# Row gathers three blocks ahead, a third output-row buffer and the spare block last in a mixture-of-experts stage

### What does this kernel compute?

```python
h = h + hier_moe(rms_norm_2(h, norm_ffn_g), ...)

def hier_moe(x, wg, bg, we, be, w_gate, w_up, w_down):
    ...                        # group, then the top 2 of its 8 experts, shares `combine`
    x_pad = xt[tok_pad].reshape(n_blk, 128, D)          # rows gathered by expert
    def expert_block(args):
        xb, e = args
        hb = jax.nn.silu(xb @ w_gate[e]) * (xb @ w_up[e])   # 1024 -> 2 x 256
        return hb @ w_down[e]                               # 256 -> 1024
    y = lax.map(expert_block, (x_pad, blk_expert)).reshape(P, D) * c_pad[:, None]
    return segment_sum(y, tok_pad, T + 1)[:T]               # added to each token's row
```

### What was edited?

GpSimd's loop issues rows_in(b + 3) first, then base(b), then rows_out(b - 1); rows_in(2) is issued ahead of the loop. XB keeps its two buffers, so rows_in(b + 3) waits for turn(b + 1). YB has three buffers, so base(b) waits for the store of block b - 3. The spare block becomes the last (b = NE = 32): its base waits for the store of block 31, and TensorE and VectorE do down(31) and result(31) ahead of the spare block's own gate_up and gated. To make room for the third YB, the two halves of HB become one written in place (silu into HB, then the product over it), so silu(b) waits for the transposes of block b - 2; PICKS gets memory of its own, small tables move into the places of `cols` and `MASKS`, and the routing's scratch moves within the arena.

```diff
@@ -2443,10 +2444,11 @@
         R = [part(20 * T + 256 * k, (NT, NE)) for k in range(3)]
         IDROWS = [part(19 * T + P * k, (P,)) for k in range(6)]
         EARLY = part(19 * T + 768, (NT, NE))
-        PICKS = part(21 * T, (2, NT, NE))
-        PRODUCT = part(21 * T + 512, (2, NT, NE))
+        PICKS = sb("PICKS", [P, 2, NT, NE])
+        PRODUCT = part(21 * T, (2, NT, NE))
...
@@ -2493,9 +2500,9 @@
         XTHI = [rounded("XTHI0", "RA", 7 * T, [P, ND, P]), rounded("XTHI1", "RC", 6 * T, [P, ND, P])]
         XTLO = [rounded("XTLO0", "arena", 24 * T, [P, ND, P]), rounded("XTLO1", "SQUARES", 0, [P, ND, P])]
         XTF = RA[:, 7, :].rearrange("p (k t) -> p k t", k=ND)
-        HB = [part(23 * T + 512 * k, (512,)) for k in range(2)]
+        HB = [part(23 * T + 256 * k, (256,)) for k in range(2)]
         HT = [RC[:, 7, 256 * k:256 * (k + 1)].rearrange("p (k t) -> p k t", k=2) for k in range(2)]
-        YB = [part(20 * T, (T,)), RA[:, 6, :]]
+        YB = [part(20 * T, (T,)), RA[:, 6, :], part(21 * T, (T,))]
...
@@ -2568,13 +2575,11 @@
         s_odone = sem("s_odone")
 
         BATCHES = (0, 3), (3, 6), (6, 8)
-        SPARE = 28
         LISTING = 7
 
         def expert_of(b):
 
-            n = b if b < SPARE else b - 1
-            return n % NGRP * EPG + n // NGRP
+            return b % NGRP * EPG + b // NGRP
 
...
@@ -2599,7 +2604,7 @@
                         sp.wait_ge(s_h2st[1], 16 * NT // 2)
                     else:
                         sp.wait_ge(s_down, b - NRW + 1)
-                    if b == SPARE:
+                    if b == NE:
                         sp.wait_ge(s_blk, 1)
...
@@ -2787,10 +2792,12 @@
                         turn(b + 1)
                     if b == 1:
                         slot_shares(0, NT)
+                    if b == NE:
+                        down(b - 1)
                     gate_up(b)
                     if b == 1:
                         slot_shares(NT, 2 * NT)
-                    if b:
+                    if 0 < b < NE:
                         down(b - 1)
...
@@ -2849,8 +2856,8 @@
                 def silu(b):
                     act.wait_ge(s_gu, b + 1)
                     if b >= 2:
-                        act.wait_ge(s_hb, b - 1)
-                    act.activation(HB[b % 2][:, 256:512], PS[:, 2 + b % 2, 0:256], ACT.Silu).then_inc(s_gact, 1)
+                        act.wait_ge(s_hbt, b - 1)
+                    act.activation(HB[b % 2], PS[:, 2 + b % 2, 0:256], ACT.Silu).then_inc(s_gact, 1)
 
...
@@ -2902,21 +2909,21 @@
                 def rows_in(b):
                     if b >= 2:
                         pool.wait_ge(s_xgt, b - 1)
-                    if b == SPARE:
+                    if b == NE:
                         pool.wait_ge(s_listed, 16)
                     pool.indirect_dma_start(XB[b % 2], None, xn_dram, block_tokens(b),
                                             bounds_check=T - 1, oob_is_err=False).then_inc(s_xland[b % 2], 16)
 
                 def base(b):
-                    if b >= 2:
-                        pool.wait_ge(s_yst[b % 2], 16 * (b // 2))
-                    pool.indirect_dma_start(YB[b % 2], None, out_rows, block_tokens(b),
-                                            bounds_check=T - 1, oob_is_err=False).then_inc(s_base[b % 2], 16)
+                    if b >= 3:
+                        pool.wait_ge(s_yst[b % 3], 16 * (b // 3))
+                    pool.indirect_dma_start(YB[b % 3], None, out_rows, block_tokens(b),
+                                            bounds_check=T - 1, oob_is_err=False).then_inc(s_base[b % 3], 16)
 
                 def rows_out(b):
                     pool.wait_ge(s_yb, b + 1)
-                    pool.indirect_dma_start(out_rows, block_tokens(b), YB[b % 2], None,
-                                            bounds_check=T - 1, oob_is_err=False).then_inc(s_yst[b % 2], 16)
+                    pool.indirect_dma_start(out_rows, block_tokens(b), YB[b % 3], None,
+                                            bounds_check=T - 1, oob_is_err=False).then_inc(s_yst[b % 3], 16)
 
                 pool.wait_ge(s_xzero, 1)
                 pool.wait_ge(s_slots, 1)
@@ -2935,16 +2942,17 @@
                                                 LPAIR[:, u, m, :], None, bounds_check=NOVER * P - 1,
                                                 oob_is_err=False).then_inc(s_listst, 16)
 
+                rows_in(2)
                 for b in range(NS):
-                    if b not in (SPARE, SPARE + 1):
+                    if b + 3 < NS:
+                        rows_in(b + 3)
+                    if b < NE:
                         base(b)
-                    if b + 2 < NS:
-                        rows_in(b + 2)
                     if b:
                         rows_out(b - 1)
-                    if b in (SPARE, SPARE + 1):
-                        pool.wait_ge(s_yst[(b - 1) % 2], 16 * ((b - 1) // 2 + 1))
-                        base(b)
+                    if b == NE:
+                        pool.wait_ge(s_yst[(NE - 1) % 3], 16 * ((NE - 1) // 3 + 1))
+                        base(NE)
                     if b == LISTING:
                         pool.wait_ge(s_listrows, 1)
                     if LISTING <= b < LISTING + NT:
@@ -2953,8 +2961,8 @@
                         pool.wait_ge(s_listst, 16 * 2 * NT)
                         pool.dma_start(LISTI[:], list_dram.rearrange("(b p) o -> p b o", p=P)).then_inc(s_listed, 16)
                 rows_out(NS - 1)
-                for k in range(2):
-                    pool.wait_ge(s_yst[k], 16 * ((NS + 1 - k) // 2))
+                for k in range(3):
...
@@ -3162,9 +3170,7 @@
 
                 def gated(b):
                     dve.wait_ge(s_gact, b + 1)
-                    if b >= 2:
-                        dve.wait_ge(s_hbt, b - 1)
-                    dve.tensor_tensor(HB[b % 2][:, 0:256], HB[b % 2][:, 256:512], PS[:, 2 + b % 2, 256:512],
+                    dve.tensor_tensor(HB[b % 2], HB[b % 2], PS[:, 2 + b % 2, 256:512],
                                       ALU.mult).then_inc(s_hb, 1)
...
@@ -3176,12 +3182,12 @@
 
                 def result(b):
                     dve.wait_ge(s_down, b + 1)
-                    dve.wait_ge(s_base[b % 2], 16 * (b // 2) + 16)
-                    if b == SPARE:
+                    dve.wait_ge(s_base[b % 3], 16 * (b // 3) + 16)
+                    if b == NE:
                         share = LISTI[:, 0, 1:2].bitcast(F32)
                     else:
                         share = CSLOT[:, expert_of(b):expert_of(b) + 1]
-                    dve.scalar_tensor_tensor(YB[b % 2], banks(6), share, YB[b % 2], ALU.mult, ALU.add
+                    dve.scalar_tensor_tensor(YB[b % 3], banks(6), share, YB[b % 3], ALU.mult, ALU.add
                                              ).then_inc(s_yb, 1)
 
...
@@ -3232,10 +3238,12 @@
                         if b == 1:
                             share_rows(NT, 2 * NT)
                         lower(b + 1)
+                    if b == NE:
+                        result(b - 1)
                     gated(b)
                     if b == 1:
                         slot_shares()
-                    if b:
+                    if 0 < b < NE:
                         result(b - 1)
                     hidden(b)
```

More of the change, by code:

```diff
@@ L100, in build @@
         ident, mean, before = square[:, 0, :], square[:, 1, :], square[:, 2, :]
-        cols = sb("cols", [P, ND, NROWS])
+        cols = region("cols", [P, ND, NROWS])
         small = sb("small", [P, 320])
@@ L203, in build @@
         yh_dram = nc.dram_tensor("yh_dram", [ND, P, T], F32).ap()
+        at_byte["MASKS"] = (nc.sbuf_base + 31) // 32 * 32
         MASKS = sb("MASKS", [P, LEVELS + 1, P], U8)
@@ L2445, in build @@
         EARLY = part(19 * T + 768, (NT, NE))
-        PICKS = part(21 * T, (2, NT, NE))
-        PRODUCT = part(21 * T + 512, (2, NT, NE))
+        PICKS = sb("PICKS", [P, 2, NT, NE])
+        PRODUCT = part(21 * T, (2, NT, NE))
+        QUEUED = part(23 * T + HALF, (2, NT, NE))
         SHAREROWS = ([RC[:, 7, HALF + P * k:HALF + P * (k + 1)] for k in range(4)]
-                     + [part(21 * T + 512 + P * k, (P,)) for k in range(4)])
+                     + [part(23 * T + HALF + P * k, (P,)) for k in range(4)])
         WROUTE = part(22 * T, (ND, NGRP + NE))
@@ L2462, in build @@
         GGRP, GGRP2 = (part(22 * T + 960 + 32 * k, (NT, NGRP)) for k in range(2))
-        OFBLOCK = part(21 * T + 512, (NOVER, NE))
+        OFBLOCK = part(23 * T + HALF, (NOVER, NE))
         COUNTED = part(22 * T, (NE,))
@@ L2467, in build, with instead @@
         CHOSEN = [small[:, 216 + 8 * k:224 + 8 * k] for k in range(2)]
[L2468 to L2473, removed]
+        def instead(name, where, floats, shape, dt=F32):
+            return nc.alloc_sbuf_tensor_at(name, shape, dt, offset=at_byte[where] + 4 * floats)
+        ONES = instead("ONES", "MASKS", 0, [P, P])
+        IOTA = instead("IOTA", "MASKS", P, [P, P])
```

(24 more changed lines are left out.)

### Where does the old version spend its time?

The page is one execution under the profiler, slowest core; times in us unless marked ns, Lnnn a source line. Parts: engine busy times, 40 slices in busy tenths (PEclk is TensorE's granted clock), DMA queues, the critical chain, the costliest instruction groups (busy, mean ns, idle before and its releaser), DMA issues. The chain is left out here.

```text
span 2997.6 us, 32183 instructions
## 1 busy us (share of the span) xinstructions
PE 2698.3 (90%) x12208; PEld 2125.7 (71%) x12208; DVE 1621.9 (54%) x2155; ACT 1166.3 (39%) x1710; POOL 339.1 (11%) x288
## 2 busy tenths in 40 slices
PE   7999999999999999999999889999996965666667
PEld 5888888888877877777777889866665854444444
DVE  5788888887333334432433247766664364444444
ACT  4244444344322225444344146645553132233222
POOL 0011011111000000000000002322212011331112
PEclk9999999999999999999999999999998977777879
DMA  3111111111241120211211413243202176555553
GB/s 125 49 43 50 50 50 50 36 50 43 92 161 67 46 85 29 71 50 50 70 56 28 138 43 120 101 141 113 53 23 88 78 313 228 215 208 217 218 216 126
DMA packets 206107, 298.78 MB, mean 100 GB/s; under 512 B 53014, under 2 KB 161111, under 8 KB 193289
## 3 DMA queue, kind: packets, MB, share of 16 engines
q1 hardware_dynamic: 190232, 268.45, 26.1%
q0 software_dynamic: 14864, 25.24, 2.6%
q10 hardware_dynamic: 864, 3.15, 0.3%
HBM read 265.16 MB, written 58.23 MB: 108 GB/s over the span
## 5 line engine op out<-in xcount | busy, mean ns | idle before, releaser
L383 PE MATMUL PS<-UHI,WHI 128*128 128x512 f32 x1008 | 416.0, 413 | 4.1 <-DVE ULO L127 4.1
L383 PE MATMUL PS<-ULO,WHI 128*128 128x512 f32 x1008 | 400.5, 397 | 0.0
L383 PE MATMUL PS<-UHI,WLO 128*128 128x512 f32 x1008 | 400.4, 397 | 0.0
L127 DVE TENSOR_TENSOR WLO<-arena,WHI 128x1024 fp32r<-128x1024 f32 x94 | 115.3, 1227 | 215.2 <-ACT WHI L123 215.0
L383 PEld LDWEIGHTS PS<-UHI,WHI 128*128 128x128 f32 x1008 | 190.6, 189 | 52.4 <-issue 5.5
L383 PEld LDWEIGHTS PS<-ULO,WHI 128*128 128x128 f32 x1008 | 190.7, 189 | 47.6 <-issue 5.5
L383 PEld LDWEIGHTS PS<-UHI,WLO 128*128 128x128 f32 x1008 | 190.3, 189 | 46.4
L2736 PE MATMUL PS<-square,RB 128*128 128x128 f32 x264 | 49.6, 348 | 184.8 <-DMA RB<-xn_dram,SLOTI 170.0
L1485 PE MATMUL PS<-U2HI,WHI 128*128 128x512 f32 x480 | 193.1, 402 | 2.6 <-DVE WLO L127 2.6
L1485 PE MATMUL PS<-U2HI,WLO 128*128 128x512 f32 x480 | 189.6, 395 | 0.0
L1485 PE MATMUL PS<-U2LO,WHI 128*128 128x512 f32 x480 | 189.5, 395 | 0.0
(11 more groups left out here) (464 smaller groups left out, 6237.7 us busy)
## 6 DMA issues: line engine op xcount, KB each, us to landing
arena<-in_w_in SPq DMA_DIRECT2D x88, 512.0 KB, 3.8
arena<-in_w_gate SPq DMA_DIRECT2D x13, 1024.0 KB, 4.8
arena<-in_w_up SPq DMA_DIRECT2D x13, 1024.0 KB, 7.4
arena<-in_w_down SPq DMA_DIRECT2D x13, 1024.0 KB, 11.0
qk_dram<-RA SPq DMA_DIRECT2D x32, 384.0 KB, 2.3
arena<-qk_dram SPq DMA_DIRECT2D x32, 384.0 KB, 4.5
arena<-in_w_out SPq DMA_DIRECT2D x32, 256.0 KB, 2.6
RB<-in_w_gate SPq DMA_DIRECT2D x7, 1024.0 KB, 4.9
```

The costliest lines, as they stand in the source:

```text
L127: return eng.tensor_tensor(dst, src, hi.bitcast(F32), ALU.subtract)
L383: last = pe.matmul(o[:, h * HALF:(h + 1) * HALF], x[:, k, :], y[:, k, h * HALF:(h + 1) * HALF], start=(k == r == 0), stop=(k == ND - 1 and ...
```

### How long did it take before?

| what | value |
| --- | --- |
| time, median of 3 runs | 2997.7 us (2994.4 to 2998.95) |
| the profiled execution | 2999.45 us |
| its span in the profile | 2997.6 us |
| TensorE busy over the span | 2698.3 us (90%) |
| mean granted TensorE clock | 0.95 |
| first to last rows_in (L2907) issued | 2425.1 to 2953.5 us |
| first TensorE transpose of rows (L2736) in the chain, last addition (L3184) | at 2434.63 us, from 2986.11 to 2987.40 us |
| rows_in, issue to landing, min / median / max | 2.6 / 4.8 / 12.3 us |
| TensorE waits in L2736 for rows of xn_dram, 2482 to 2908 us | 156.7 us, 12 times |
| GpSimd waits in L2913 for the store of YB, same stretch | 85.8 us (arena), 31.2 us (RA) |
| DMA in that stretch | 94.22 MB, mean 221 GB/s |

### What did the forecast say?

The prediction took a loop of waits through the buffers, not an engine, to bound the kernel: 33 blocks from 553 to 370 us at 11.2 us each, so 2997.7 - 183 = about 2815 us, range 2783 to 2870 us.

### Did it help?

Change in run time: -6.2%.

| | before | after |
| --- | --- | --- |
| median time | 2998.32 us (4 runs) | 2812.93 us (4 runs, 2808.89 to 2816.76) |
| ratio | | 0.9382, 95% interval 0.9363 to 0.9400 |
| span of the profiled execution | 2997.6 us | 2810.2 us |
| first transpose of rows to the end of the last addition | 2434.6 to 2987.4, 552.8 us | 2432.0 to 2801.1, 369.1 us |
| from there to the end | 10.2 us | 9.1 us |

The kernel is 6.2% faster, 185 us. The expert stage accounts for it: it went from 552.8 to 369.1 us, or from 16.8 to 11.2 us a block. The page after, in its 40 slices (now of 70 us each, in tenths), shows the last stage filled. In the slices that lie wholly in it TensorE stands at 9, its clock at 9, and the DMA engines, which stood at 5 to 6, at 8 to 9.

What follows compares the result with a forecast made beforehand.

Steps and rivals of the forecast that it cites:

- The two prices read from the trace before: Expert stage before the change: 17.7 us a block in the loop, 10.2 us of TensorE for a block whose rows are there.
- The new limit: Expert stage after the change: TensorE at 10.2 us a block or transfers at 11.1 us, taken as 11.2 us.
- With stores and gathers of 9 to 12 us both fit into that slack.: GpSimd's queue: row gather has nearly two blocks to land; base waits for an older store, its rows wanted almost two blocks later.
- The rival: Expert stage: small gathers starve behind unpausing weight transfers, base and spare block late, ending near 3010 us; chance of slower 0.03.
- The clock: TensorE's granted clock, 0.82 while it waits, should rise towards full, which the 10.2 us a block already supposes.
- The spare block and the smaller moves: Stage end: spare block costs little, its store and base gather beside its own matmuls; HB in place and moved tables off the path.

### Why was the prediction right, and the step that missed?

**The main cause.** The 185 us come from a loop of waits that the change opened: a block's store (9.2 us), then in GpSimd's queue the gather of the output rows that waited for it, behind that the gather of the token rows (9.3 us), then TensorE up to the next such store. This took 35.4 us for two blocks, and the stage of 33 blocks 552.8 us; after the change the stage takes 369.1 us. Undoing parts showed that two edits do it together (kernel before on the same chips: 2996.7 to 2999.1 us):

| kernel | time, us |
| --- | --- |
| neither (only the spare block last and the moved tables) | 3006.1 |
| row gathers first and three ahead, two output buffers | 2852.6 |
| third output buffer, old order of issue | 2877.7 |
| both: the change | 2812.9 |

The two are worth 153.5 and 128.4 us alone and 193.2 together. With the third buffer left out, base waited again for the store of the block two before, and the stores ran one behind the other, 13.7 us a block. With the old order put back, the row gather stood again behind the store's issue, and with it behind the addition, 13.3 us a block. Each edit alone opens the loop at one place only, and both together run into the next limit.

**The two prices read from the trace before: 17.7 us a block in the loop, and 10.2 us of TensorE for a block whose rows are there.** Both held. With the loads of the down weights left out from the sixth block on, TensorE ran without a wait at 10.15 us a block and the kernel took 2790.0 us.

**The new limit.** The prediction said that TensorE and the transfers would stand close, took 3.9 MB a block at 352 GB/s, and settled on 11.2 us and 370 us for the stage. The stage took 369.1 us, 11.2 us a block, and the transfers ran at a mean of 354 GB/s. That they, and not TensorE, are the limit was shown from both sides: a third of the gate and up matmuls left out changed nothing (2812.0 us), a third of the weights' bytes left out gained 22.9 us.

Not shown is that it is their rate, as the prediction had it, and not the latency of one gather in a loop. The chain of waits after the change holds the landing of the output-row gather, 17 us, and a share of 0.92 is not full: at full share the same transfers would take 11.1 * 0.92 = 10.2 us a block (an estimate), TensorE's own pace. The run with the output-row gather put ahead of the token-row gather took 2820.3 us, but it does not settle this. The output-row gather then waited for a store, 14 times in 284 us, and was issued no earlier: 3.8 us (median) behind the store ahead of it in the queue, where it was 3.0 us. The token-row gather came 5.3 us behind that store, where it was 1.3 us.

Part of the exact hit is luck. The rate came from one stretch of 49 us at a DMA share of 0.89, and the 11.1 us from it was rounded up by feel. The 369.1 us, too, are not 33 equal blocks: 23 us pass before the first addition starts, and from its start to the start of the last one it is 344.5 us, 10.8 us a block.

**The step that missed: "With stores and gathers of 9 to 12 us both fit into that slack."** The latencies were those of half-loaded DMA engines. At a share of 0.92 the token-row gather took 14.5 us (median), the store 12.6 and the output-row gather 16.5, and the last did not fit: VectorE waited for it 24 times, 81.7 us in all, in the middle 284 us. The token-row gather just fitted (TensorE waited for it 2.0 us in 4 waits). How little slack there is lies in the order of issue. The gather of output rows for block b stands in GpSimd's queue behind the store of block b - 2, which waits for that block's result, so it has two blocks less the 5.1 us from the start of that block's addition to its own issue: 22.3 - 5.1 = 17.2 us in the chain after the change, and 20.4 - 5.1 = 15.3 us had the blocks gone at TensorE's 10.2 us. The prediction gave it "almost two blocks", which is right; what it mis-sized is the latency under load. The time came out all the same because the loop with this latency and the rate that the prediction took give the same pace, 11.1 us a block. The rival, gathers that starve behind weights that never pause, was right in direction: everything landed later. But the gathers shared the engines and did not starve, and the total rate rose from 221 to 354 GB/s.

The Trainium skill says in "DMA: Bandwidth & Descriptors", section "Issuing engines are not separate DMA queues", that DMAs of all engines run on the same 16 DMA engines and interleave. By that rule the trace agrees: with a block's 3 MB of weights coming every 11 us in place of every 18, SyncE's third weight load of a block went from 10.7 to 18.8 us as GpSimd's gathers went from 5.2 to 14.5. The table of the same page of the Trainium skill in "Measured (HBM→SBUF, 128 partitions, SWDGE, issued from GpSimd)" has 425 GB/s for a transfer of 16 MB with a single core at work; the mixed loads, gathers and stores here held 354 GB/s at a DMA share of 0.92, so for this kernel the measured rate is used.

**The clock.** The granted clock, 0.82 in a stretch of the stage before, was 0.98 to 1.00 once TensorE no longer stood idle for 13 us in every second block (156.7 us in 12 waits). The 10.2 us a block, read in a stretch of the kernel before where the granted clock was 1.00, supposed this, and TensorE's chain at 10.15 us bears it out.

**The spare block and the smaller moves.** They were said to cost little and to lie off the path. Alone, with the loop left closed, they made the kernel 7 us slower (3006.1 against 2999.1 us, ratio 1.0028, interval 1.0018 to 1.0038): little, but not nothing. The loss lies in the last five blocks (64.3 us from the 28th addition to the last, for 55.7 before): as the 29th the spare block had broken the slow loop once, and two blocks took 15.5 us each in place of 27.0 and 10.2. That points at the spare block's place and not at the moved tables, but no run moved it alone, and what they cost within the whole change was not measured. At the end of the stage the store of the last expert's block and the spare block's gather of output rows did not show in the chain; TensorE's own matmuls did.

### What carries over to other kernels?

When a queue that issues in order holds both gathers ahead and stores behind, look at what each entry stands behind as well as at what it waits for. Here a spare buffer without the new order left 65 us on the table, and the new order without the buffer 40 us. Price the state after an opened loop by bytes over the rate of a stretch that is already loaded, which came out well here, and expect each single transfer's latency to grow there: here by 1.4 times (the store) to 2.8 times (the token-row gather). If a wait then shows on one gather, that can be the limit or what the load makes of it. To test it by issuing the gather earlier, check in the trace that it was issued earlier and that nothing else in the queue came later; in the run made for this here neither held.

### What did the runs show of the hardware?

- Three kernels (the change, a third of the gate and up matmuls less, the output-row gather first) moved 354, 354 and 351 GB/s in the middle of the stage, each at a DMA share of 0.92. That is no proven ceiling: stretches of 70 us in the changed kernel lay between 338 and 372 GB/s, at shares of 0.87 to 0.96. The first 1 MB load of a block's weights went from 4.8 us before the change (at a share of 0.60) to 7.7 us in the changed kernel, and the third from 10.7 to 18.8 us.
- When load was taken away, the latencies fell back: without the down weights the row gather took 7.9 us and the output-row gather 6.9 us (medians from 2622 to 2694 us) at a share of 0.82, where in the changed kernel they took 15.1 and 17.3 us in the same stretch at 0.95. The latency halved or more for 0.13 less of the share.
- TensorE's granted clock was 1.00 over 72 us without a wait, 0.99 over the middle of the changed stage, 0.95 where a third of the gate and up matmuls was left out and it was busy for 233 of 284 us, and 0.80 before the change, over 426 us with a long wait in every second block.
